# Feed-forward first pass with both parts of x side by side in one matmul, and its epilogue spread over ScalarE, VectorE and GpSimd

## The chip, the cores and the metric

The kernel runs on one core of one Trainium2 chip. The metric is device time in microseconds, the median of several runs.

## The reference

Two layers of an encoder on 256 tokens of width 1024 in float32. Each layer has two feed-forward halves (FFNs), one before and one after the mixers, so the FFN below runs four times in the kernel:

```python
def swiglu(x, w1, w3, w2):
    return (jax.nn.silu(x @ w1) * (x @ w3)) @ w2          # w1, w3: 1024 x 2816, w2: 2816 x 1024

for i in range(2):
    x = x + 0.5 * swiglu(rms_norm(x, norm_ffn1[i]), ffn1_w1[i], ffn1_w3[i], ffn1_w2[i])
    ...   # h = rms_norm(x); RWKV-7, conformer convolution and latent attention, gated, merged, @ w_o, added to x
    x = x + 0.5 * swiglu(rms_norm(x, norm_ffn2[i]), ffn2_w1[i], ffn2_w3[i], ffn2_w2[i])
```

## The kernel before

Features lie on the 128 partitions and tokens in the free dimension. Every product is taken in three parts: a weight w and an activation x are each split into a rounded high part and a rest, and w_hi x_hi + w_hi x_lo + w_lo x_hi is summed. The weights come as one stream of tiles of 128 x 1024 (512 KB): SyncE loads a tile, ScalarE rounds it to `whi`, VectorE takes the rest `wlo`, and TensorE uses it; each of the three stages has three slots. An FFN is 66 such tiles: in the first pass (44 tiles) tiles 2j and 2j+1 give chunk j of x @ w1 and x @ w3, side by side in one PSUM bank; in the second pass (22 tiles) the gated chunks `gg` are multiplied by w2, with `gg`'s high and low parts side by side as one moving operand of 512 columns. The norm's root is not applied to x: VectorE multiplies the products by it as it takes them out of PSUM ("scaled"), then come sigmoid (ScalarE), two products (VectorE), rounding (ScalarE) and the rest (VectorE). The norm's sums are ready only after the second pair of tiles, so the root and chunk 0 are worked on there. Each engine works in program order, so these steps are interleaved with the rounding of the next weight tiles.

Of the kernel before, what the change touches and what calls it, by code (L numbers as in the profile page):

```python
# [30 lines left out]
P = 128  # L31
# [34 lines left out]
T_END = T_FFN2 + 3 * NFF  # L66
NORM_BANK = 6
RAW, HL = 3, 3
FFN_BANKS = 6
TILES = -(-T_END // RAW) * RAW  # L70

DOWN_ENDS = [((c + 1) * NFF - 1) // KC for c in range(KC)]
# [170 lines left out]
def program(nc, x, pos, stream, vecs, cst_in, msk_in, lora, wuq_in, wukv_in, out, known):  # L243
    ctx = ExitStack()
    with ctx:
# [61 lines left out]
        ang = view(F1, 4, S)  # L307
        g_s, g_f = view(F1 + 6 * S, 2, S), view(F1 + 8 * S, 2, S)
        pos_i = view(F1 + 10 * S, S)

        lat = view(M0, QC + KVC, S)
        rope_in = view(M0 + 5 * S, S)
# [14 lines left out]
        rn8 = view(MB + 7 * Q1, 2, S)  # L327
        wuq = view(MB + 7 * Q1 + 2 * S, QC, H * QK)
        W2 = MB + 7 * Q1 + 2 * S + QC * H * QK
        assert F1 + 11 * S <= MB + 7 * Q1 + 2 * S  # L330
        wukv = view(W2, KVC, H * (NOPE + 64))
        mx = view(W2 + 2048, 2, 4)
        cv_tmp = view(W2 + 2048 + 8, 2, S)
# [116 lines left out]
        @block.gpsimd  # L450
        def _(pool):
            pool.dma_start(vec_t[:, :], vecs[0]).then_inc(vec_in, 16)
            nc.gpsimd.memset(zero_b[:, :], 0.0).then_inc(zeros_set, 1)
            nc.gpsimd.memset(vfirst[:, :, :], 0.0).then_inc(zeros_set, 1)

            def first_norm(base):
                for c in range(1, KC - 1):
                    pool.wait_ge(first_squares, base * KC + (c + 1))
                    if c > 1:
                        pool.wait_ge(first_sums, base * (KC - 2) + (c - 1))  # L460
                    settled(pool)
                    nc.gpsimd.tensor_tensor(fsq[:, 0, :], fsq[:, 0, :], fsq[:, c, :], ALU.add).then_inc(first_sums, 1)  # L462

            def norm(i):
                for c in range(1, KC - 1):
                    pool.wait_ge(*act.at(("squares", i, c)))
                    if c > 1:
                        pool.wait_ge(*poo.at(("sums", i, c - 1)))
                    settled(pool)
                    nc.gpsimd.tensor_tensor(fsq[:, 0, :], fsq[:, 0, :], fsq[:, c, :], ALU.add)\  # L470
                        .then_inc(*poo.mark(("sums", i, c)))

            first_norm(0)
            pool.dma_start(msk[:, :], msk_in).then_inc(masks_in, 16)
            loop, L = layers(pool)
            pool.wait_ge(*vec.at(("g lo", 0, 2)))
            settled(pool)
            pool.dma_start(pos_i.bitcast(mybir.dt.int32), pos).then_inc(pos_in, 16)
            pool.dma_start(lo_w[:, :, :], lora[L]).then_inc(lora_in, 16)
            pool.dma_start(wuq, wuq_in[L]).then_inc(uk_in, 16)  # L480
            pool.dma_start(wukv, wukv_in[L]).then_inc(uk_in, 16)
            norm(1)
            pool.wait_ge(*vec.at(("rstd", 1)))
            settled(pool)
            for c in range(KC):
                nc.gpsimd.tensor_tensor(fsq[:, c, :], xT[:, c, :], rstd[:, 1, :], ALU.mult)\
                    .then_inc(*poo.mark(("x normed", c)))
            pool.wait_ge(*vec.at(("h lo", KC - 1)))
            settled(pool)
            nc.gpsimd.memset(upad[:, :, 0:HALF], 0.0).then_inc(*poo.mark("pad left"))  # L490
            nc.gpsimd.memset(upad[:, :, HALF + S:], 0.0).then_inc(*poo.mark("pad right"))
            for c in range(2, 4):
                pool.wait_ge(*vec.at(("glu", c)))
                if c == 2:
                    pool.wait_ge(vec_in, L * 16 + 16)
                settled(pool)
                for t in range(TAPS):
                    w = vv("cv_w", c * TAPS + t)
                    src = upad[:, c, t:t + S]
                    if t == 0:  # L500
                        if c == 2:
                            pool.wait_ge(*poo.at("pad left"))
                            pool.wait_ge(*poo.at("pad right"))
                            settled(pool)
                        nc.gpsimd.tensor_scalar(cvo[:, c, :], src, w, vv("cv_b", c), ALU.mult, ALU.add)\
                            .then_inc(*poo.mark(("conv", c, 0)))
                    else:
                        nc.gpsimd.tensor_scalar(cv_tmp[:, t % 2, :], src, w, None, ALU.mult)\  # L508
                            .then_inc(*poo.mark(("tap", c, t)))
                        pool.wait_ge(*poo.at(("tap", c, t)))  # L510
                        nc.gpsimd.tensor_tensor(cvo[:, c, :], cvo[:, c, :], cv_tmp[:, t % 2, :], ALU.add)\  # L511
                            .then_inc(*poo.mark(("conv", c, t)))
            norm(2)
            pool.wait_ge(*vec.at(("hx lo", 2, KC - 1)))
            pool.dma_start(vec_t[:, :], vecs[L + 1]).then_inc(vec_in, 16)
            first_norm(L + 1)
            loop.__exit__(None, None, None)
            pool.wait_ge(masks_in, 16)
            pool.wait_ge(pos_in, DEPTH * 16)
            pool.wait_ge(vec_in, (DEPTH + 1) * 16)  # L520
            pool.wait_ge(lora_in, DEPTH * 16)
            pool.wait_ge(uk_in, DEPTH * 32)
# [3 lines left out]
        def _(pe):  # L526
            TE = nc.tensor

            def products(o, wh, wl, hi, lo, first, last, **kw):
                TE.matmul(o, wh, hi, start=first, stop=False, **kw)  # L530
                TE.matmul(o, wh, lo, start=False, stop=False, **kw)  # L531
                return TE.matmul(o, wl, hi, start=False, stop=last, **kw)  # L532

            def col_tile(n, slot, o, hi, lo):

# [37 lines left out]

            def ffn(f, tile0):
                t0 = L * TILES + tile0
                first_tiles((lambda k: (first_lo, L * KC + (k + 1))) if f == 0 else (lambda k: vec.at(("hx lo", 2, k))),
                            hx_hi, hx_lo,
                            [(t0 + e, (tile0 + e) % HL, bank[0][:, e * S:(e + 1) * S], e == 0) for e in range(2)])
                for j in range(1, NFF):
                    if j >= FFN_BANKS:  # L580
                        pe.wait_ge(*vec.at(("ab", f, j - FFN_BANKS)))
                    for e in range(2):
                        n = 2 * j + e
                        col_tile(t0 + n, (tile0 + n) % HL, bank[j % FFN_BANKS][:, e * S:(e + 1) * S], hx_hi, hx_lo)
                    if j == 1:
                        norm(2 * f)
                for b in range(KC * NFF):
# [6 lines left out]
                    elif j == 0 and m >= 2:  # L594
                        pe.wait_ge(*vec.at(("residual", f, m - 2)))
                    o, slot = bank[6 + m % 2], (tile0 + n) % HL
                    TE.matmul(o[:, :], whi[:, slot, w], gg[:, j, :, :], start=j == 0, stop=False, skip_group_check=True)  # L597
                    last = TE.matmul(o[:, 0:S], wlo[:, slot, w], gg[:, j, 0, :], start=False, stop=j == NFF - 1,  # L598
                                     skip_group_check=True)
                    if b % KC == KC - 1:  # L600
                        last.then_inc(tile_used, 1)
                    elif j == NFF - 1:
# [432 lines left out]
        def _(sc):  # L1035
# [42 lines left out]

            def ffn(f, tile0):
                def sig(j):  # L1080
                    sc.wait_ge(*vec.at(("ab", f, j)))
                    SE.activation(g_s[:, j % 2, :], ab[:, j % 3, 0, :], ACT.Sigmoid).then_inc(*act.mark(("sig", f, j)))

                def g_round(j):
                    sc.wait_ge(*vec.at(("glu", f, j)))
                    SE.copy(gg[:, j, 0, :], g_f[:, j % 2, :]).then_inc(*act.mark(("g hi", f, j)))

                for j in range(NFF):
                    hi(L, tile0 + 2 * j + HL)
                    if j > 1:  # L1090
                        sig(j - 1)
                    hi(L, tile0 + 2 * j + 1 + HL)
                    if j == 1:
                        root(2 * f)
                        sig(0)
                    if j:
                        g_round(j - 1)
                sig(NFF - 1)
                g_round(NFF - 1)
                for n in range(NFF):  # L1100
# [247 lines left out]
        def _(ve):  # L1348
# [84 lines left out]
                yield  # L1433

            def ffn(f, tile0):
                def scaled(j):
                    used(tile0 + 2 * j + 1)
                    TT(ab[:, j % 3, :, :], bank[j % FFN_BANKS].rearrange("p (i t) -> p i t", i=2),
                       rstd[:, 1:2, :].broadcast_to([P, 2, S]), ALU.mult).then_inc(*vec.mark(("ab", f, j)))

                def glu(j):
                    ve.wait_ge(*act.at(("sig", f, j)))
# [7 lines left out]
                        .then_inc(*vec.mark(("g lo", f, j)))  # L1450

                for j in range(NFF):
                    if j > 1:
                        scaled(j - 1)
                    lo(L, tile0 + 2 * j + HL)
                    if j > 1:
                        glu(j - 1)
                    lo(L, tile0 + 2 * j + 1 + HL)
                    if j == 1:
                        root(2 * f)  # L1460
                        scaled(0)
                        glu(0)
                    if j:
                        g_rest(j - 1)
                scaled(NFF - 1)
                glu(NFF - 1)
                g_rest(NFF - 1)
                rope = angles() if f == 0 else iter(())
# [545 lines left out]
```

## Time and profile before

| | |
|---|---|
| median of 3 runs | 1854.79 us (1851.65 to 1859.36) |
| profiled execution | 1848.6 us, its span 1846.8 us |
| TensorE matmul busy | 1659.1 us, 90% |
| VectorE busy | 1261.2 us, 68% |
| ScalarE busy | 763.6 us, 41% |
| GpSimd busy | 326.2 us, 18% |
| chain that ended last | PE 70%, DVE 14%, issue 8%, ACT 5%, DMA 3% |
| of it by line | L530, L531, L532 13% each; L597 9%; L598 4% |
| first matmul of L597 (second pass of the first FFN) | 147.1 us |
| granted TensorE clock, mean | 0.947 |

The span is one profiled execution; busy times are sums over it, and the chain is followed back from the last instruction. L530 to L532 are the three products of a weight chunk in a helper that all first-pass tiles and most projections use; L597 and L598 are the second pass.

### The profile page before, as it was taken

Reading aid. Unit: us, or ns where it says so; the run is one execution under the profiler, and the core shown is the slowest. Engines: PE = TensorE matmul, PEld = TensorE weight load, DVE = VectorE, ACT = ScalarE, POOL = GpSimd, SP = SyncE. Lnnn points to the kernel's source line nnn. Section 1 sums busy time; section 2 is a strip of 40 time slices with the busy share of each in tenths; the row PEclk is TensorE's granted clock in tenths of the full one; section 3 lists DMA queues with packets and bytes.
Section 4 is the critical chain, followed back from the end, with each engine's and each line's share of the span. In section 5 each row is a group of like instructions: output and inputs, shape, how many; then the busy total and the mean of one; then the engine's idle time right before and its main releaser. Section 6 shows DMA issues by size and latency. Waiting matters only on the chain.

```text
span 1846.8 us, 43724 instructions
## 1 busy us (share of the span) xinstructions
PE 1659.1 (90%) x17089; PEld 1529.1 (83%) x17089; DVE 1261.2 (68%) x1780; ACT 763.6 (41%) x1153; POOL 326.2 (18%) x324
## 2 busy tenths in 40 slices
PE   6999999768888989999999999986688888899999
PEld 6999877657877969999889989765578778799997
DVE  5677746888747466777666777388976475667776
ACT  5444642226214125544444456423451231355444
POOL 1000209980000001000000002299600000010001
PEclk9999999788988999999999999998889889999999
DMA  5755522211202024555556554221121020245555
GB/s 191 258 183 186 170 91 69 69 58 69 82 26 69 27 67 162 182 184 177 194 197 228 184 184 171 69 81 67 59 76 53 25 81 26 92 152 192 183 185 194
DMA packets 62928, 231.51 MB, mean 125 GB/s; under 512 B 7025, under 2 KB 8049, under 8 KB 61841
## 3 DMA queue, kind: packets, MB, share of 16 engines
q1 hardware_dynamic: 61488, 221.34, 35.2%
q0 software_dynamic: 1248, 7.46, 1.1%
q8 instruction: 140, 2.29, 0.5%
q14 instruction: 52, 0.42, 0.1%
HBM read 228.02 MB, written 1.05 MB: 124 GB/s over the span
## 4 chain that ended last, share of the span: by engine, by line
PE 70%; DVE 14%; issue 8%; ACT 5%; DMA 3%; DVEq 0%; ACTq 0%; SPq 0%; POOLq 0%
PE banks L530 13%; PE banks L531 13%; PE banks L532 13%; PE banks L597 9%; PE banks L598 4%; DMA raw<-in_stream 2%; DVE wlo L1355 2%; ACT whi L1042 2%; PE banks L898 2%; PE banks L896 2%; PE banks L887 1%; PE banks L706 1%; PE banks L836 1%; DVE arena L1796 1%; DVE arena L1627 1%
## 5 line engine op out<-in xcount | busy, mean ns | idle before, releaser
L1355 DVE TENSOR_TENSOR wlo<-raw,whi 128x1024 fp32r<-128x1024 f32 x417 | 514.1, 1236 | 377.5 <-ACT whi L1042 376.3
L1042 ACT CAST whi<-raw 128x1024 fp32r<-128x1024 f32 x417 | 435.7, 1048 | 434.0 <-PE banks L532 292.8
L530 PE MATMUL banks<-hx,whi 128*128 128x256 f32 x1696 | 491.0, 290 | 51.6 <-DVE wlo L1355 17.8
L531 PE MATMUL banks<-hx,whi 128*128 128x256 f32 x1696 | 485.6, 286 | 0.0
L532 PE MATMUL banks<-hx,wlo 128*128 128x256 f32 x1696 | 485.4, 286 | 0.0
L530 PEld LDWEIGHTS banks<-hx,whi 128*128 128x128 f32 x1696 | 331.2, 195 | 57.4 <-issue 23.5
L531 PEld LDWEIGHTS banks<-hx,whi 128*128 128x128 f32 x1696 | 331.6, 196 | 0.2
L532 PEld LDWEIGHTS banks<-hx,wlo 128*128 128x128 f32 x1696 | 331.3, 195 | 0.0
L530 PE MATMUL banks<-h,whi 128*128 128x256 f32 x896 | 282.7, 316 | 19.3 <-DVE wlo L1355 9.0
L531 PE MATMUL banks<-h,whi 128*128 128x256 f32 x896 | 269.2, 300 | 0.0
L532 PE MATMUL banks<-h,wlo 128*128 128x256 f32 x896 | 268.6, 300 | 0.0
L597 PE MATMUL banks<-gg,whi 128*128 128x512 f32 x704 | 244.3, 392 | 0.0
L530 PEld LDWEIGHTS banks<-h,whi 128*128 128x128 f32 x896 | 188.3, 210 | 34.4 <-issue 11.3
L598 PE MATMUL banks<-gg,wlo 128*128 128x256 f32 x704 | 196.8, 280 | 0.0
L531 PEld LDWEIGHTS banks<-h,whi 128*128 128x128 f32 x896 | 188.7, 211 | 2.5 <-issue 2.4
L470 POOL TENSOR_TENSOR arena<-arena 128x256 f32<-128x256 f32 x24 | 21.9, 913 | 951.4 <-ACT arena L1070 951.4
L532 PEld LDWEIGHTS banks<-h,wlo 128*128 128x128 f32 x896 | 188.1, 210 | 0.0
L597 PEld LDWEIGHTS banks<-gg,whi 128*128 128x128 f32 x704 | 132.2, 188 | 29.0
L508 POOL TENSOR_SCALAR arena<-arena,vec_t 128x256 f32<-128x256 f32 x120 | 144.7, 1206 | 0.0
L598 PEld LDWEIGHTS banks<-gg,wlo 128*128 128x128 f32 x704 | 132.2, 188 | 0.0
L511 POOL TENSOR_TENSOR arena<-arena 128x256 f32<-128x256 f32 x120 | 117.0, 975 | 10.0
L462 POOL TENSOR_TENSOR arena<-arena 128x256 f32<-128x256 f32 x18 | 15.8, 876 | 366.9 <-ACT arena L1065 353.6
(272 smaller groups left out, 2159.0 us busy)
## 6 DMA issues: line engine op xcount, KB each, us to landing
raw<-in_stream SPq DMA_DIRECT2D x417, 512.0 KB, 3.5
arena<-in_wuq POOLq DMA_DIRECT2D x2, 1152.0 KB, 9.9
lo_w<-in_lora POOLq DMA_DIRECT2D x2, 1024.0 KB, 6.5
arena<-in_wukv POOLq DMA_DIRECT2D x2, 1024.0 KB, 13.2
xT<-in_x SPq DMA_DIRECT2D x1, 1024.0 KB, 4.9
out<-xT SPq DMA_DIRECT2D x8, 128.0 KB, 2.5
consts<-in_cst SPq DMA_DIRECT2D x1, 578.5 KB, 8.4
vec_t<-in_vecs POOLq DMA_DIRECT2D x3, 112.0 KB, 3.7
```

Of the source, the lines that this page charges most:

```text
L470: nc.gpsimd.tensor_tensor(fsq[:, 0, :], fsq[:, 0, :], fsq[:, c, :], ALU.add)\
L508: nc.gpsimd.tensor_scalar(cv_tmp[:, t % 2, :], src, w, None, ALU.mult)\
L511: nc.gpsimd.tensor_tensor(cvo[:, c, :], cvo[:, c, :], cv_tmp[:, t % 2, :], ALU.add)\
L530: TE.matmul(o, wh, hi, start=first, stop=False, **kw)
L531: TE.matmul(o, wh, lo, start=False, stop=False, **kw)
L532: return TE.matmul(o, wl, hi, start=False, stop=last, **kw)
L597: TE.matmul(o[:, :], whi[:, slot, w], gg[:, j, :, :], start=j == 0, stop=False, skip_group_check=True)
L598: last = TE.matmul(o[:, 0:S], wlo[:, slot, w], gg[:, j, 0, :], start=False, stop=j == NFF - 1, skip_group_check=True)
L896: TE.matmul(bank[3 * q + 1][e, o], mn[e, 1, 4 * q + x, t, :], zz[e, 4 * q + x, t, :], start=True, stop=True)
L898: m = TE.matmul(bank[3 * q + 2][e, o], zz[e, 4 * q + x, t, :], mn[e, 1, 4 * q + x, t, :], start=True, stop=True)
L1042: SE.copy(whi[:, m % HL, :], raw[:, m % RAW, :]).then_inc(hi_ready, 1)
L1355: TT(wlo[:, m % HL, :], raw[:, m % RAW, :], whi[:, m % HL, :].bitcast(F), ALU.subtract)\
```

## The change

In the first pass the two products with `whi` become one matmul of 512 columns (x_hi and x_lo side by side), as the second pass has it; a tile's output takes a whole bank, so six banks hold three pairs of tiles instead of six. The halves of a bank must then be added: ScalarE copies the two low halves of a pair (2 x 256 columns) to SBUF, VectorE adds the high halves from PSUM, and GpSimd multiplies the pair by the norm's root in SBUF. The three loads that GpSimd issues in the first FFN wait for chunk 1 instead of chunk 2.

```diff
--- before.py
+++ after.py
@@ -66,7 +66,7 @@
 T_END = T_FFN2 + 3 * NFF
 NORM_BANK = 6
 RAW, HL = 3, 3
-FFN_BANKS = 6
+FFN_SLOTS = 3
 TILES = -(-T_END // RAW) * RAW
 
 DOWN_ENDS = [((c + 1) * NFF - 1) // KC for c in range(KC)]
@@ -307,6 +307,7 @@
         ang = view(F1, 4, S)
         g_s, g_f = view(F1 + 6 * S, 2, S), view(F1 + 8 * S, 2, S)
         pos_i = view(F1 + 10 * S, S)
+        low = view(F1 + 11 * S, 2, S)
 
         lat = view(M0, QC + KVC, S)
         rope_in = view(M0 + 5 * S, S)
@@ -327,7 +328,7 @@
         rn8 = view(MB + 7 * Q1, 2, S)
         wuq = view(MB + 7 * Q1 + 2 * S, QC, H * QK)
         W2 = MB + 7 * Q1 + 2 * S + QC * H * QK
-        assert F1 + 11 * S <= MB + 7 * Q1 + 2 * S
+        assert F1 + 13 * S <= MB + 7 * Q1 + 2 * S
         wukv = view(W2, KVC, H * (NOPE + 64))
         mx = view(W2 + 2048, 2, 4)
         cv_tmp = view(W2 + 2048 + 8, 2, S)
@@ -470,15 +471,27 @@
                     nc.gpsimd.tensor_tensor(fsq[:, 0, :], fsq[:, 0, :], fsq[:, c, :], ALU.add)\
                         .then_inc(*poo.mark(("sums", i, c)))
 
+            def scaled(f, j):
+
+                pool.wait_ge(*vec.at(("summed", f, j) if j else ("rstd", 2 * f)))
+                settled(pool)
+                nc.gpsimd.tensor_tensor(ab[:, j % 3, :, :], ab[:, j % 3, :, :],
+                                        rstd[:, 1:2, :].broadcast_to([P, 2, S]), ALU.mult)\
+                    .then_inc(*poo.mark(("ab", f, j)))
+
             first_norm(0)
             pool.dma_start(msk[:, :], msk_in).then_inc(masks_in, 16)
             loop, L = layers(pool)
-            pool.wait_ge(*vec.at(("g lo", 0, 2)))
+            for j in range(3):
+                scaled(0, j)
+            pool.wait_ge(*vec.at(("g lo", 0, 1)))
             settled(pool)
             pool.dma_start(pos_i.bitcast(mybir.dt.int32), pos).then_inc(pos_in, 16)
             pool.dma_start(lo_w[:, :, :], lora[L]).then_inc(lora_in, 16)
             pool.dma_start(wuq, wuq_in[L]).then_inc(uk_in, 16)
             pool.dma_start(wukv, wukv_in[L]).then_inc(uk_in, 16)
+            for j in range(3, NFF):
+                scaled(0, j)
             norm(1)
             pool.wait_ge(*vec.at(("rstd", 1)))
             settled(pool)
@@ -513,6 +526,8 @@
             norm(2)
             pool.wait_ge(*vec.at(("hx lo", 2, KC - 1)))
             pool.dma_start(vec_t[:, :], vecs[L + 1]).then_inc(vec_in, 16)
+            for j in range(NFF):
+                scaled(1, j)
             first_norm(L + 1)
             loop.__exit__(None, None, None)
             pool.wait_ge(masks_in, 16)
@@ -530,6 +545,11 @@
                 TE.matmul(o, wh, hi, start=first, stop=False, **kw)
                 TE.matmul(o, wh, lo, start=False, stop=False, **kw)
                 return TE.matmul(o, wl, hi, start=False, stop=last, **kw)
+
+            def parts(o, wh, wl, both, first, last):
+
+                TE.matmul(o, wh, both, start=first, stop=False, skip_group_check=True)
+                return TE.matmul(o[:, 0:S], wl, both[:, 0, :], start=False, stop=last, skip_group_check=True)
 
             def col_tile(n, slot, o, hi, lo):
 
@@ -573,15 +593,26 @@
 
             def ffn(f, tile0):
                 t0 = L * TILES + tile0
-                first_tiles((lambda k: (first_lo, L * KC + (k + 1))) if f == 0 else (lambda k: vec.at(("hx lo", 2, k))),
-                            hx_hi, hx_lo,
-                            [(t0 + e, (tile0 + e) % HL, bank[0][:, e * S:(e + 1) * S], e == 0) for e in range(2)])
+                for n in range(2):
+                    pe.wait_ge(lo_ready, t0 + n + 1 + RAW)
+                for k in range(KC):
+                    pe.wait_ge(*((first_lo, L * KC + (k + 1)) if f == 0 else vec.at(("hx lo", 2, k))))
+                    for n in range(2):
+                        slot, w = (tile0 + n) % HL, slice(k * P, (k + 1) * P)
+                        last = parts(bank[n], whi[:, slot, w], wlo[:, slot, w], hx[:, k, :, :], k == 0, k == KC - 1)
+                        if k == KC - 1:
+                            last.then_inc(tile_used, 1)
                 for j in range(1, NFF):
-                    if j >= FFN_BANKS:
-                        pe.wait_ge(*vec.at(("ab", f, j - FFN_BANKS)))
-                    for e in range(2):
-                        n = 2 * j + e
-                        col_tile(t0 + n, (tile0 + n) % HL, bank[j % FFN_BANKS][:, e * S:(e + 1) * S], hx_hi, hx_lo)
+                    if j >= FFN_SLOTS:
+                        pe.wait_ge(*vec.at(("summed", f, j - FFN_SLOTS)))
+                    for n in range(2 * j, 2 * j + 2):
+                        pe.wait_ge(lo_ready, t0 + n + 1 + RAW)
+                        slot = (tile0 + n) % HL
+                        for k in range(KC):
+                            w = slice(k * P, (k + 1) * P)
+                            last = parts(bank[n % (2 * FFN_SLOTS)], whi[:, slot, w], wlo[:, slot, w], hx[:, k, :, :],
+                                         k == 0, k == KC - 1)
+                        last.then_inc(tile_used, 1)
                     if j == 1:
                         norm(2 * f)
                 for b in range(KC * NFF):
@@ -594,9 +625,7 @@
                     elif j == 0 and m >= 2:
                         pe.wait_ge(*vec.at(("residual", f, m - 2)))
                     o, slot = bank[6 + m % 2], (tile0 + n) % HL
-                    TE.matmul(o[:, :], whi[:, slot, w], gg[:, j, :, :], start=j == 0, stop=False, skip_group_check=True)
-                    last = TE.matmul(o[:, 0:S], wlo[:, slot, w], gg[:, j, 0, :], start=False, stop=j == NFF - 1,
-                                     skip_group_check=True)
+                    last = parts(o, whi[:, slot, w], wlo[:, slot, w], gg[:, j, :, :], j == 0, j == NFF - 1)
                     if b % KC == KC - 1:
                         last.then_inc(tile_used, 1)
                     elif j == NFF - 1:
@@ -1078,14 +1107,23 @@
 
             def ffn(f, tile0):
                 def sig(j):
-                    sc.wait_ge(*vec.at(("ab", f, j)))
+                    sc.wait_ge(*poo.at(("ab", f, j)))
                     SE.activation(g_s[:, j % 2, :], ab[:, j % 3, 0, :], ACT.Sigmoid).then_inc(*act.mark(("sig", f, j)))
+
+                def low_half(j):
+                    if j:
+                        sc.wait_ge(*vec.at(("summed", f, j - 1)))
+                    used(tile0 + 2 * j + 1)
+                    SE.copy(low, banks[:, 2 * (j % FFN_SLOTS):2 * (j % FFN_SLOTS) + 2, S:2 * S])\
+                        .then_inc(*act.mark(("low", f, j)))
 
                 def g_round(j):
                     sc.wait_ge(*vec.at(("glu", f, j)))
                     SE.copy(gg[:, j, 0, :], g_f[:, j % 2, :]).then_inc(*act.mark(("g hi", f, j)))
 
                 for j in range(NFF):
+                    if j:
+                        low_half(j - 1)
                     hi(L, tile0 + 2 * j + HL)
                     if j > 1:
                         sig(j - 1)
@@ -1095,6 +1133,7 @@
                         sig(0)
                     if j:
                         g_round(j - 1)
+                low_half(NFF - 1)
                 sig(NFF - 1)
                 g_round(NFF - 1)
                 for n in range(NFF):
@@ -1433,10 +1472,10 @@
                 yield
 
             def ffn(f, tile0):
-                def scaled(j):
-                    used(tile0 + 2 * j + 1)
-                    TT(ab[:, j % 3, :, :], bank[j % FFN_BANKS].rearrange("p (i t) -> p i t", i=2),
-                       rstd[:, 1:2, :].broadcast_to([P, 2, S]), ALU.mult).then_inc(*vec.mark(("ab", f, j)))
+                def summed(j):
+                    ve.wait_ge(*act.at(("low", f, j)))
+                    TT(ab[:, j % 3, :, :], banks[:, 2 * (j % FFN_SLOTS):2 * (j % FFN_SLOTS) + 2, 0:S], low, ALU.add)\
+                        .then_inc(*vec.mark(("summed", f, j)))
 
                 def glu(j):
                     ve.wait_ge(*act.at(("sig", f, j)))
@@ -1450,19 +1489,18 @@
                         .then_inc(*vec.mark(("g lo", f, j)))
 
                 for j in range(NFF):
-                    if j > 1:
-                        scaled(j - 1)
+                    if j > 0:
+                        summed(j - 1)
                     lo(L, tile0 + 2 * j + HL)
                     if j > 1:
                         glu(j - 1)
                     lo(L, tile0 + 2 * j + 1 + HL)
                     if j == 1:
                         root(2 * f)
-                        scaled(0)
                         glu(0)
                     if j:
                         g_rest(j - 1)
-                scaled(NFF - 1)
+                summed(NFF - 1)
                 glu(NFF - 1)
                 g_rest(NFF - 1)
                 rope = angles() if f == 0 else iter(())
```

## Rows read from the trace of the kernel before

**Rows 1.** Windows: stretch, length, busy (instructions) by engine, PEclk, DMA share, GB/s.
```profile
34.00:40.00 6.00, 5.12 (x42) 4.92 (x42) 4.94 (x10) 3.14 (x6) 0.00 (x0) 1.00 0.16 61
...
66.00:126.00 60.00, 60.00 (x502) 60.00 (x502) 44.26 (x65) 29.07 (x43) 0.00 (x0) 1.00 0.57 192
...
154.50:200.00 45.50, 45.50 (x265) 40.08 (x264) 35.53 (x54) 24.65 (x32) 4.21 (x5) 1.00 0.60 195
```

**Rows 2.** Timeline of VectorE where the passes meet: start, us, what, idle before.
```profile
149.95 0.69 DVE L1438 TENSOR_TENSOR arena<-banks,arena 128x512 f32<-128x512 f32 x1
...
152.48 0.43 DVE L1449 TENSOR_TENSOR gg<-arena,gg 128x256 fp32r<-128x256 f32 x1 [0.47 <-ACT gg L1086]
153.43 2.36 DVE L1355 TENSOR_TENSOR wlo<-raw,whi 128x1024 fp32r<-128x1024 f32 x2 [0.53 <-ACT whi L1042]
```

**Rows 3.** Groups by line: busy us, mean ns of one, idle before and its releasers.
```profile
L470 POOL TENSOR_TENSOR arena<-arena 128x256 f32<-128x256 f32 x24 | 21.9, 913 | 951.4 <-ACT arena L1070 951.4
...
L1317 ACT ACTIVATE arena<-banks 128x512 f32<-128x512 f32 x8 | 4.8, 598 | 2.8 <-PE banks L923 2.8
```

## The prediction

> TensorE bounds the FFN. In steady first pass it is busy all of 60 us for 502 matmuls, 0.120 us each, so a weight chunk of three takes 0.359 us; the second pass, whose pairs have the very shapes that the change brings (512 and 256 columns), takes 45.5 us for 265, so 0.343 us a chunk [rows 1]. The columns stay the same; one matmul's fixed cost goes. Over 4 x 44 x 8 = 1408 chunks the difference of 0.0135 to 0.015 us gives 19 to 21 us at most, some 4.9 us per FFN.
>
> Not all of it arrives. At the start of an FFN, tiles are short because the root comes late (TensorE 5.12 of 6 us busy between 34 and 40 [rows 1]) and, in the first FFN of a layer, because GpSimd's loads share the DMA; there a faster TensorE only waits. I count 16 of 44 tiles in those two FFNs, which leaves 3 us each.
>
> The chain of a chunk grows: VectorE's 0.69 us [rows 2] becomes a ScalarE copy of 0.60 us, an add of about 0.69 us and a GpSimd product of 2 x 0.913 us or a little more [rows 3], in all about 2 us or more longer, since the copy mostly runs while VectorE is at a weight tile. In steady state this is hidden in a pair's 5.5 us. It shows twice in each FFN: behind the root (about 1.5 us where DMA doesn't hide it) and where the passes meet. There chunk 21 was ready at 152.9 us [rows 2] and was wanted 21 x 0.345 us after 147.1, at 154.4; now it comes near 155, and the weight tile behind it, done at 154.6 before [rows 2], near 156.5 where 155.5 is wanted: 1 to 1.5 us lost. So the first FFNs gain about 1.7 us each, the second about 2 us each, 7 to 8 us in all, and I forecast slightly faster, 1847 us.
>
> It ends slower if GpSimd's pass takes well over 2 us while VectorE uses the same memory, or GpSimd's issuing of loads holds chunk 3 back: 4 us more per FFN would give 1863 us.
>
> The range is 1838 to 1858 us. Chances: faster by over 0.5% 0.39, within 0.5% 0.49, slower by over 0.5% 0.12.

## The result, and the profile after

The changed kernel takes 1890.45 us (median; 1886.87 to 1891.05), the kernel before 1854.6 us. The ratio is 1.019, with a 95% interval from 1.017 to 1.021: slower by some 36 us, where 1847 us was forecast.

The page of the changed kernel, its groups by line (busy us, mean ns of one, idle before and its releasers). L551 and L552 are the new pair of matmuls, L478 is GpSimd's product, L1111 the sigmoid, L1482 the first gated product:

```profile
span 1889.0 us, 41524 instructions
...
PE 1670.4 (88%) x15681; PEld 1458.2 (77%) x15681; DVE 1268.1 (67%) x1780; ACT 805.3 (43%) x1241; POOL 500.1 (26%) x412
...
PE 51%; DVE 17%; issue 13%; ACT 9%; POOL 7%; DMA 2%; DVEq 1%; ACTq 0%; POOLq 0%; SPq 0%
...
L551 PE MATMUL banks<-hx,whi 128*128 128x512 f32 x1408 | 510.4, 405 | 30.9 <-DVE wlo L1394 30.1
...
L478 POOL TENSOR_TENSOR arena<-arena 128x512 f32<-128x512 f32 x88 | 172.7, 1963 | 380.6 <-DVE arena L1477 321.7
...
L551 PE MATMUL banks<-gg,whi 128*128 128x512 f32 x704 | 247.9, 396 | 12.2 <-DVE gg L1488 10.4
...
L1111 ACT ACTIVATE arena<-arena 128x256 f32<-128x256 f32 x88 | 36.7, 417 | 218.5 <-POOL arena L478 218.5
L1482 DVE TENSOR_TENSOR arena<-arena 128x256 f32<-128x256 f32 x88 | 37.3, 424 | 134.9 <-ACT arena L1111 134.9
```

TensorE still looks busy for 88% of the span, but its share of the chain that ended last fell from 70% to 51%, and GpSimd, which was not on the chain before, has 7% of it. ScalarE waits 218.5 us for GpSimd and VectorE 134.9 us for ScalarE. The second pass, which waited for nothing before, now waits 10.4 us for the last gated chunk.

The same stretch of steady first pass as in [rows 1], in the windows of the changed kernel (stretch, length, busy time and instructions of TensorE's matmuls, its weight loads, VectorE, ScalarE and GpSimd, granted clock, DMA share, GB/s):

```profile
66.00:126.00 60.00, 59.78 (x330) 49.90 (x329) 41.82 (x61) 31.99 (x50) 22.33 (x11) 1.00 0.53 183
```

330 matmuls in 60 us are 165 chunks, 0.364 us each. Before, 502 matmuls were 167 chunks, 0.359 us each. The starts of the matmuls say it more exactly: a pair of tiles, 16 chunks, takes 5.87 us in this stretch and took 5.76 us before. So even here, with one matmul fewer per chunk, no time was gained. TensorE looks busy all the same, because the records of its matmuls overlap; a delay shows in their starts, which mostly lie 0.35 us apart for matmuls of 512 columns, but not here:

```profile
93.15 0.40 PE L551 MATMUL banks<-hx,whi 128*128 128x512 f32 x1
93.39 0.28 PE L552 MATMUL banks<-hx,wlo 128*128 128x256 f32 x1
93.72 0.50 PE L551 MATMUL banks<-hx,whi 128*128 128x512 f32 x1
```

The chain of work that ended last says why. The columns are start, us, and what the chain runs through; this is the changed kernel from 88.9 us:

```profile
88.91 2.11 POOL arena L478
91.04 0.04 ACT arena L1111
...
91.37 1.04 ACT whi L1071
92.43 0.06 DVE wlo L1394
...
93.58 0.42 DVE gg L1488
94.00 0.61 DVE arena L1477
94.65 0.10 issue
94.78 2.11 POOL arena L478
```

There is no TensorE in it at all, and it closes on itself. From one product of GpSimd to the next it takes 94.78 - 88.91 = 5.87 us: 2.13 for the product, 0.33 for the sigmoid, 1.06 for rounding a weight tile, 1.15 for that tile's rest, 0.42 for the rest of the gated chunk, 0.78 for the add and the hand-over. All but the first are the steps that the two engines take in program order. In the kernel before, the same stretch of the chain was TensorE's matmuls and nothing else, in pieces like this one:

```profile
88.31 0.12 PE banks L530
```

GpSimd's product beside VectorE's work (timeline: start, us, what, idle before). First a steady pair, then the last product of the first FFN, beside which VectorE does nothing:

```profile
88.04 0.68 DVE L1477 TENSOR_TENSOR arena<-banks,arena 128x512 f32<-128x512 f32 x1
88.64 1.22 DVE L1394 TENSOR_TENSOR wlo<-raw,whi 128x1024 fp32r<-128x1024 f32 x1
91.49 0.42 DVE L1482 TENSOR_TENSOR arena<-arena 128x256 f32<-128x256 f32 x1 [1.63 <-ACT arena L1111]
...
88.91 2.10 POOL L478 TENSOR_TENSOR arena<-arena 128x512 f32<-128x512 f32 x1 [3.77 <-DVE arena L1477]
...
159.34 1.28 POOL L478 TENSOR_TENSOR arena<-arena 128x512 f32<-128x512 f32 x1 [3.77 <-DVE arena L1477]
```

The same instruction takes 1.28 us alone and 2.10 us when VectorE's weight rest is under way. That rest ends at 89.86, and GpSimd ends 1.15 us later: all but 0.13 us of its 1.28 us came after VectorE was done.

Behind the root of the first FFN, the changed kernel's timelines of GpSimd, ScalarE, VectorE and TensorE:

```profile
34.26 1.28 POOL L478 TENSOR_TENSOR arena<-arena 128x512 f32<-128x512 f32 x1 [11.72 <-DVE arena L1425]
35.58 0.42 ACT L1111 ACTIVATE arena<-arena 128x256 f32<-128x256 f32 x1 [2.00 <-POOL arena L478]
38.74 1.26 POOL L478 TENSOR_TENSOR arena<-arena 128x512 f32<-128x512 f32 x1 [3.20 <-DVE arena L1477]
38.82 2.27 DVE L1394 TENSOR_TENSOR wlo<-raw,whi 128x1024 fp32r<-128x1024 f32 x1 [0.25 <-ACT whi L1071]
41.14 0.79 PE L551 MATMUL banks<-hx,whi 128*128 128x512 f32 x1 [2.74 <-DVE wlo L1394]
```

ScalarE and VectorE work off all of chunk 0 here before they turn to the next weight tile. GpSimd's product stands in that line, and its second one holds up the rest of the tile that TensorE needs: 2.27 us instead of 1.22. TensorE waits 2.74 us.

Where the passes meet in the first FFN, the changed kernel's timeline of VectorE and TensorE:

```profile
152.60 0.68 DVE L1477 TENSOR_TENSOR arena<-banks,arena 128x512 f32<-128x512 f32 x1
...
158.48 0.68 DVE L1477 TENSOR_TENSOR arena<-banks,arena 128x512 f32<-128x512 f32 x1
...
162.46 0.43 DVE L1488 TENSOR_TENSOR gg<-arena,gg 128x256 fp32r<-128x256 f32 x1 [0.47 <-ACT gg L1122]
...
162.94 0.50 PE L551 MATMUL banks<-gg,whi 128*128 128x512 f32 x1 [2.59 <-DVE gg L1488]
```

And its windows there, and of the first FFN's start (columns as in [rows 1]):

```profile
161.00:164.00 3.00, 1.06 (x5) 0.93 (x6) 1.87 (x4) 2.05 (x4) 0.00 (x0) 0.91 0.03 12
164.00:167.00 3.00, 3.00 (x10) 2.30 (x10) 2.97 (x5) 1.77 (x3) 0.00 (x0) 0.52 0.32 106
167.00:170.00 3.00, 3.00 (x19) 2.62 (x19) 1.79 (x5) 1.47 (x3) 0.00 (x0) 1.00 0.87 288
...
38.00:44.00 6.00, 3.26 (x12) 2.56 (x11) 5.71 (x8) 3.97 (x6) 1.26 (x1) 0.72 0.25 89
```

The second pass begins at 152.5 us. The add of the last chunk but one runs only then, and the last gated chunk is ready at 162.9, 10.4 us into the second pass; before it was 5.7 us (147.2 to 152.9 [rows 2]). TensorE waits 2.59 us, and behind the wait the granted clock is 0.52 for three microseconds, in which it does 10 matmuls where the next window has 19. Behind the root, TensorE is busy for 3.26 us of six, at a clock of 0.72; before, no stretch behind the root looked like this (5.12 of 6 us between 34 and 40, at 1.00 [rows 1]).

The spans of all four FFNs, read from the first and last matmuls of each pass (for the second FFN of a layer, from the last matmul before it), in us:

| | first passes | sum | second passes | sum |
|---|---|---|---|---|
| before | 131.5, 128.2, 132.3, 128.2 | 520.2 | 60.7 each | 242.8 |
| changed | 136.6, 131.2, 137.1, 130.8 | 535.7 | 65.6, 64.7, 64.7, 64.6 | 259.6 |

So 15.5 us were lost in the first passes and 16.8 us in the second ones, 32.3 us. The two profiled executions themselves lie 1889.0 - 1846.8 = 42.2 us apart, the medians 36.

Where in the first passes it was lost shows when each is cut behind its eighth pair of tiles (here from a pass's own first matmul to that of the ninth pair, and from there to the second pass):

| | first 8 pairs | sum | other 14 pairs | sum |
|---|---|---|---|---|
| before | 50.90, 47.15, 51.61, 47.15 | 196.8 | 80.64 each | 322.6 |
| changed | 54.28, 49.87, 56.35, 49.84 | 210.3 | 82.25, 80.98, 80.73, 80.57 | 324.5 |

The starts lost 13.5 us. In the steady part the change gained nothing and lost 1.9 us.

### The profile page after: what moved, and what is told of

It reads as the page before. It is cut to its first block, busy times and chain, and to the rows that moved or that the text cites. A ratio compares the mean times of both kernels' runs of the same rounds, so it can differ in the third digit from the quotient of the medians.

```text
span 1889.0 us, 41524 instructions
## 1 busy us (share of the span) xinstructions
PE 1670.4 (88%) x15681; PEld 1458.2 (77%) x15681; DVE 1268.1 (67%) x1780; ACT 805.3 (43%) x1241; POOL 500.1 (26%) x412
## 4 chain that ended last, share of the span: by engine, by line
PE 51%; DVE 17%; issue 13%; ACT 9%; POOL 7%; DMA 2%; DVEq 1%; ACTq 0%; POOLq 0%; SPq 0%
PE banks L551 12%; POOL arena L478 7%; PE banks L552 6%; ACT whi L1071 6%; PE banks L545 5%; PE banks L547 5%; PE banks L546 5%; DVE wlo L1394 3%; PE banks L927 2%; DVE arena L1477 2%; DMA raw<-in_stream 2%; PE banks L925 2%; DVE gg L1488 1%; PE banks L865 1%; PE banks L916 1%
## 5 line engine op out<-in xcount | busy, mean ns | idle before, releaser
L1394 DVE TENSOR_TENSOR wlo<-raw,whi 128x1024 fp32r<-128x1024 f32 x417 | 519.5, 1249 | 272.1 <-ACT whi L1071 266.7
L551 PE MATMUL banks<-hx,whi 128*128 128x512 f32 x1408 | 510.4, 405 | 30.9 <-DVE wlo L1394 30.1
L1071 ACT CAST whi<-raw 128x1024 fp32r<-128x1024 f32 x417 | 434.7, 1046 | 220.0 <-PE banks L552 123.5
L552 PE MATMUL banks<-hx,wlo 128*128 128x256 f32 x1408 | 398.3, 283 | 0.0
L551 PEld LDWEIGHTS banks<-hx,whi 128*128 128x128 f32 x1408 | 269.3, 191 | 106.4 <-DVE wlo L1394 30.1
L478 POOL TENSOR_TENSOR arena<-arena 128x512 f32<-128x512 f32 x88 | 172.7, 1963 | 380.6 <-DVE arena L1477 321.7
L552 PEld LDWEIGHTS banks<-hx,wlo 128*128 128x128 f32 x1408 | 270.7, 192 | 0.1
L551 PE MATMUL banks<-gg,whi 128*128 128x512 f32 x704 | 247.9, 396 | 12.2 <-DVE gg L1488 10.4
L471 POOL TENSOR_TENSOR arena<-arena 128x256 f32<-128x256 f32 x24 | 21.8, 910 | 756.3 <-ACT arena L1099 756.3
L552 PE MATMUL banks<-gg,wlo 128*128 128x256 f32 x704 | 197.4, 280 | 0.0
L551 PEld LDWEIGHTS banks<-gg,whi 128*128 128x128 f32 x704 | 132.8, 189 | 46.1 <-DVE gg L1488 11.6
L552 PEld LDWEIGHTS banks<-gg,wlo 128*128 128x128 f32 x704 | 132.9, 189 | 0.0
L1111 ACT ACTIVATE arena<-arena 128x256 f32<-128x256 f32 x88 | 36.7, 417 | 218.5 <-POOL arena L478 218.5
L1482 DVE TENSOR_TENSOR arena<-arena 128x256 f32<-128x256 f32 x88 | 37.3, 424 | 134.9 <-ACT arena L1111 134.9
L545 PE MATMUL banks<-hx,whi 128*128 128x256 f32 x288 | 88.6, 308 | 39.6 <-DVE arena L1602 18.0
```

The source lines that it names most:

```text
L478: nc.gpsimd.tensor_tensor(ab[:, j % 3, :, :], ab[:, j % 3, :, :], rstd[:, 1:2, :].broadcast_to([P, 2, S]), ALU.mult)\
L551: TE.matmul(o, wh, both, start=first, stop=False, skip_group_check=True)
L552: return TE.matmul(o[:, 0:S], wl, both[:, 0, :], start=False, stop=last, skip_group_check=True)
L1071: SE.copy(whi[:, m % HL, :], raw[:, m % RAW, :]).then_inc(hi_ready, 1)
L1394: TT(wlo[:, m % HL, :], raw[:, m % RAW, :], whi[:, m % HL, :].bitcast(F), ALU.subtract)\
```

## The experiments

### VectorE multiplies by the root itself

```diff
+                def scaled(j):
+                    ve.wait_ge(*vec.at(("summed", f, j)))
+                    TT(ab[:, j % 3, :, :], ab[:, j % 3, :, :], rstd[:, 1:2, :].broadcast_to([P, 2, S]), ALU.mult)\
+                        .then_inc(*vec.mark(("ab", f, j)))
...
                         summed(j - 1)
+                    if j > 1:
+                        scaled(j - 1)
```

GpSimd's products go. The shared right-hand side, the whole banks and ScalarE's copy stay.

> The changed kernel, but VectorE multiplies by the root itself, in SBUF, right behind its add; GpSimd takes no part. Theory (the ring): with the change the pairs of the first pass follow each other every 5.87 us, not the 5.53 us that the matmuls need, because each step waits for the one before in a ring over three engines: GpSimd's product 2.10, sigmoid 0.33 to 0.42, rounding of a weight tile 1.04, its rest 1.14, rest of the gated chunk 0.33, add 0.6, and 0.2 to GpSimd again. Without GpSimd the ring is about 2.3 - 0.7 = 1.6 us shorter, near 4.3 us, so pairs come every 5.53 us; the second pass takes its 60.7 us again and no wait for the last gated chunk is left; 1838 to 1850 us in all. Rival (the matmul side: whole banks, only three pairs of them, the copy of the low halves on ScalarE, the shared right-hand side): nothing of that is undone, so the time stays above 1880 us and the pitch near 5.87 us.

Measured: 1845.97 us, ratio 0.997 (0.995 to 0.999). First passes 133.5, 126.9, 131.3 and 124.9 us, second passes 60.8, 60.7, 60.7 and 60.7 us. The timeline of VectorE:

```profile
100.83 0.68 DVE L1463 TENSOR_TENSOR arena<-banks,arena 128x512 f32<-128x512 f32 x1
101.55 0.69 DVE L1468 TENSOR_TENSOR arena<-arena 128x512 f32<-128x512 f32 x1
...
105.02 1.22 DVE L1380 TENSOR_TENSOR wlo<-raw,whi 128x1024 fp32r<-128x1024 f32 x1 [0.81 <-ACT whi L1057]
...
106.49 0.68 DVE L1463 TENSOR_TENSOR arena<-banks,arena 128x512 f32<-128x512 f32 x1
```

Its windows:

```profile
66.00:126.00 60.00, 60.00 (x342) 51.99 (x341) 51.95 (x77) 35.50 (x54) 0.00 (x0) 1.00 0.56 194
```

Putting GpSimd's product on VectorE gives back all of the loss, though VectorE then works 51.95 us of the 60. The matmul side is acquitted. One number of the expectation was off here: pairs come every 106.49 - 100.83 = 5.66 us, not 5.53, with TensorE busy throughout. In the last FFN of the same run they came every 5.55 us. The first FFN's first pass is still 2.0 us longer than before the change: without GpSimd's products its loads start at 41.65 us instead of 46.11, and TensorE then waits 3.87 us for a weight tile.

### GpSimd's product alone, in the kernel before

```diff
                     used(tile0 + 2 * j + 1)
-                    TT(ab[:, j % 3, :, :], bank[j % FFN_BANKS].rearrange("p (i t) -> p i t", i=2),
-                       rstd[:, 1:2, :].broadcast_to([P, 2, S]), ALU.mult).then_inc(*vec.mark(("ab", f, j)))
+                    V.tensor_copy(ab[:, j % 3, :, :], bank[j % FFN_BANKS].rearrange("p (i t) -> p i t", i=2))\
+                        .then_inc(*vec.mark(("copied", f, j)))
```

GpSimd multiplies by the root, with the code of the change; its loads wait for chunk 1, as in the change. VectorE's pass over PSUM becomes a copy.

> The kernel before with its three matmuls of 256 columns and six banks of pairs, but VectorE only copies the products out of PSUM and GpSimd multiplies them by the root. Theory (the ring): the ring is the same as with the whole change, since the ScalarE copy isn't on it, so pairs come every 5.87 us against 5.76 us for the matmuls; with the later start and the wait where the passes meet the time is 1875 to 1893 us. Rival (the matmul side): nothing of it is in this kernel, so it takes 1850 to 1862 us.

Measured: 1890.53 us, ratio 1.021 (1.018 to 1.024). First passes 137.1, 131.8, 137.8 and 131.8 us, second passes 66.2, 66.2, 65.3 and 66.2 us. The timeline of GpSimd:

```profile
95.25 2.10 POOL L477 TENSOR_TENSOR arena<-arena 128x512 f32<-128x512 f32 x1 [3.76 <-DVE arena L1452]
101.12 2.11 POOL L477 TENSOR_TENSOR arena<-arena 128x512 f32<-128x512 f32 x1 [3.77 <-DVE arena L1452]
106.99 2.11 POOL L477 TENSOR_TENSOR arena<-arena 128x512 f32<-128x512 f32 x1 [3.77 <-DVE arena L1452]
```

Its windows:

```profile
66.00:126.00 60.00, 60.00 (x501) 60.00 (x501) 42.29 (x61) 27.19 (x40) 22.34 (x11) 1.00 0.55 183
```

With nothing of the matmul side changed, the whole loss is there, and GpSimd's products come every 5.87 us, as in the change. This pitch is thus set by the ring and not by how the matmuls are cut. But TensorE did not follow it in this stretch: it did 501 matmuls in 60 us, as before the change (502), a pair in 5.76 us, on weight tiles that lay ready. In the other three FFNs its pairs did come every 5.87 us, from the fifth or the eighth pair on. Cut as above, the first eight pairs took 210.1 us in all (196.8 before), the other 14 took 327.6 (322.6) and the second passes 264.0 (242.7). So the ring's pitch is the small part of the loss here too, 5.0 us; the starts have 13.3 us and the second passes 21.3.

### The change with the gate taken up one pair later

```diff
                     if j > 1:
-                        glu(j - 1)
+                        glu(j - 2)
...
-                    if j:
-                        g_rest(j - 1)
+                    if j > 1:
+                        g_rest(j - 2)
```

ScalarE's sigmoid and rounding move in the same way; two chunks are left over behind the last pair.

> The changed kernel with all its work, GpSimd's product included, but ScalarE and VectorE take up the sigmoid, the gated products, their rounding and their rest one pair later, so that nobody waits for GpSimd in program order; only behind the last pair two chunks are left over. Theory (the ring, that is the waiting in program order): GpSimd's product still takes up to 2.1 us beside VectorE, but pairs come every 5.53 us; the end of the first pass still loses 1 to 1.5 us per FFN; 1843 to 1857 us in all. Rival (contention: GpSimd and VectorE hold each other up in SBUF, and that alone costs the time): the overlap is as large as before, pairs stay near 5.87 us and the time is above 1878 us.

Measured: 1843.08 us, ratio 0.994 (0.993 to 0.996). First passes 129.2, 123.4, 127.7 and 123.5 us, second passes 62.1, 62.1, 62.1 and 62.0 us. The timelines of GpSimd and VectorE, and of TensorE where the passes meet:

```profile
97.09 1.29 POOL L478 TENSOR_TENSOR arena<-arena 128x512 f32<-128x512 f32 x1 [4.16 <-DVE arena L1478]
102.76 1.29 POOL L478 TENSOR_TENSOR arena<-arena 128x512 f32<-128x512 f32 x1 [4.37 <-DVE arena L1478]
...
97.58 1.89 DVE L1395 TENSOR_TENSOR wlo<-raw,whi 128x1024 fp32r<-128x1024 f32 x1 [0.67 <-ACT whi L1071]
...
100.42 1.22 DVE L1395 TENSOR_TENSOR wlo<-raw,whi 128x1024 fp32r<-128x1024 f32 x1 [0.16 <-ACT whi L1071]
...
152.20 0.50 PE L551 MATMUL banks<-gg,whi 128*128 128x512 f32 x1 [0.41 <-DVE gg L1489]
153.95 0.50 PE L551 MATMUL banks<-gg,whi 128*128 128x512 f32 x1 [0.44 <-DVE wlo L1395]
```

All of the change's work is done, GpSimd's included, and the two engines still hold each other up: now GpSimd comes first, and VectorE's weight rest takes 1.89 us instead of 1.22. But the pitch is 102.76 - 97.09 = 5.67 us, the pace of the matmuls. The first eight pairs took 189.5 us in all, the other 14 took 313.7: 20.8 and 10.8 us less than with the change as it stands. TensorE has no wait behind the root any more. So neither the work nor the contention costs this time by itself; the waiting in program order does. Whether it would have cost as much without the contention is not shown, since here the two engines meet in another order and GpSimd's product in these rows takes 1.29 us.

## Why the prediction was wrong

**The main cause.** GpSimd's product by the norm's root was put in line with the steps of three engines that each work in program order. VectorE adds a pair, GpSimd scales it, ScalarE takes its sigmoid and only then rounds the next weight tile, VectorE takes that tile's rest and the gated chunk's rest and only then adds the next pair. This cost time in three places. At the starts of the four first passes TensorE waited 2.5 to 2.7 us for a weight tile behind the root, and the first eight pairs of tiles took 13.5 us more in all. Where the passes meet it waited 2.6 us for the last gated chunk, and the four second passes took 16.8 us more. In between, the steps close to a ring: one turn takes 5.87 us (2.13 + 0.33 + 1.06 + 1.15 + 0.42 + 0.78), and the matmuls of a pair take 5.55 or 5.65 us with the change and 5.76 us without, so the gain was lost and 1.9 us with it.

Three kernels show that it is the product and where it stands. With GpSimd's product alone put into the kernel before, that kernel took 1890.53 us. With everything of the change but that product, which VectorE did instead, the time was 1845.97 us. With the whole change, but sigmoid and gate taken up one pair later, it was 1843.08 us. The kernel before took 1854.4 us beside them, and the change as it stands 1890.45.

**Right: what bounds the kernel, and that the chain grows.** The forecast put the first pass on TensorE, which the chain of waits before bears out. It also said that a chunk's way out of PSUM gets longer by about 2 us and that this shows behind the root and where the passes meet. Both places were right, and the amount was far too small at both. The way that it named to a slower kernel, at 1863 us, was a product of well over 2 us beside VectorE, or loads that hold chunk 3 back. That is not what happened: the product took 2.10 us there, hardly over the 2 x 0.913 us of the sum, and GpSimd, its loads issued, stood waiting 1.66 us for chunk 3 in the first FFN. The kernel took 1890 us by the line in which the product stands.

**The step that failed: "in steady state this is hidden in a pair's 5.5 us".** The forecast compared one step of 2 us with the pitch. It had to add up all that stands between two starts of that step. ScalarE's next rounding stands behind the sigmoid in its program, and VectorE's next add behind the rest of that very tile; so the product is not beside these steps but in line with them. In the first FFN the chain before was matmuls only in this stretch; after, it goes 88.91 to 94.78 us without one. The last 14 pairs of the four first passes took 324.5 us against 322.6 before, and 313.7 with the gate one pair later: the waiting in this part cost 10.8 us, nearly all of it gain that did not come. TensorE does not feel the ring at once, since it first uses up weight tiles that lie ready: in the second FFN its pairs came every 5.55 us from the sixth to the eleventh and every 5.87 us from the thirteenth on. In the kernel before with GpSimd's product alone, the first FFN's steady pairs stayed at 5.76 us although the products came every 5.87 us.

**The first term that was too small: behind the root.** The forecast gave it about 1.5 us per FFN, less where the loads hide it. The first eight pairs took 3.4, 2.7, 4.7 and 2.7 us more than before, although their matmuls are shorter. All of chunk 0 is worked off there in line, with GpSimd's product in it, before the next weight tile is rounded, and the product of chunk 1 then held up that tile's rest on VectorE (2.27 us instead of 1.22). TensorE waited 2.74 us, and the granted clock fell to 0.50 from 41 to 44 us. The wait in this place was 1.22 us at the most with the product on VectorE, and there was none with the gate one pair later. In the first FFN of each layer part of the loss came some pairs later, when GpSimd's loads shared the DMA: in the third FFN TensorE waited 3.20 us for a weight tile there, where it had waited 0.34 and 0.63 us before, though ScalarE's longest wait for a tile's data was no longer (4.82 us, before 5.22). That TensorE had fewer tiles lying ready when it came to this place is the likely reason; it was not tried by itself.

**The second term that was too small: where the passes meet.** The forecast gave it 1 to 1.5 us per FFN. It was 3.9 to 4.9 us (second passes of 64.6 to 65.6 us against 60.7). The forecast started the last chunk at the time of the kernel before. But in the ring VectorE is always late: the add of the last chunk but one ran 0.1 us after the first pass's last matmul, where its counterpart had run 3 us ahead of it (144.19 against 147.2). The last gated chunk came 10.4 us into the second pass, after 5.7 us before, and TensorE waited 2.6 us for it in every FFN. In the first one the granted clock then fell from its upper level, 2.4 GHz, to about its lower, 1.2 GHz (0.52), over 164 to 167 us, and 10 matmuls went where 19 go at 1.00. The Trainium skill, "TensorE: Matmul & The Clock Gate", Part 1, says that idleness puts this clock to half; the trace agrees, and shows it in one of the four second passes, with 65.6 us there against 64.6 to 64.7, while the same wait left the clock at 1.00 in the other three. With the gate one pair later the waits were 0.41 and 0.44 us and the second passes 62.1 us.

**The term of the matmul that goes.** The forecast took 0.0135 to 0.015 us per chunk, 19 to 21 us in all, from the second pass (0.343 us a chunk). With the gate one pair later, where the steady first pass is unhindered, the last 14 pairs of a first pass took 77.65 us in the second FFN of each layer, against 80.64 before: 0.0133 us per chunk, the size that was forecast. In the first FFN of each layer they took 79.1 to 79.3 us, 0.006 to 0.007 us per chunk. A pair takes 5.55 us in the one and 5.65 in the other, with the same shapes; why was not tried.

**What contention did.** GpSimd's product took 1.28 us with VectorE idle and 2.10 us with VectorE's weight rest in front of it; in the other order the rest took 1.89 us instead of 1.22. Whoever comes second does nearly all of its work after the first is done: 1.15 of 1.28 us, and 1.09 of 1.22 us. The Trainium skill, "SBUF — State Buffer", section "SBUF: two separate sides", calls the port pair that the two share an exclusive lock, held by whoever starts first, for a VectorE instruction with two SBUF inputs against a GpSimd one that reads SBUF; the trace agrees in both orders, but for that 0.13 us. The overlap made the ring 2.10 - 1.28 = 0.82 us longer. Without it a turn would come to 5.87 - 0.82 = 5.05 us by this estimate, below the 5.55 us of the matmuls, so it may be what tipped the ring over; that is argued and no run took the overlap away. It is not enough by itself: with the gate one pair later the overlap was still there, and the kernel was fast.

**What is left.** The two profiled executions lie 42.2 us apart, and the FFNs account for 32.3 us of it. The stretches between the two FFNs of a layer took 535.4 us each with the change and 530.9 and 530.1 before, 9.8 us in all. But they also took 535.3 and 533.3 us in the run with the gate one pair later, which was faster than before. These stretches are not touched, and their spread is not put down to the change; the profiled execution before was also some 6 us below the median of its kernel, which is why the medians are only 36 us apart.

## What to carry to other kernels

When a step is moved to another engine, add up everything between two starts of that step, along each engine's program order and through the other engines, and compare the sum with the pitch of the bottleneck; a step that is short beside the pitch can still be in line with all the others. Do the same sum for the first and the last round of the loop, where nothing lies ready to cover the delay; most of the loss was there. If the sum is too long, take up the consumer one round later instead of making steps shorter, and mind what this leaves over at the end of the loop. A price for an instruction on GpSimd holds only with what VectorE does at that moment: here 1.28 or 2.10 us.

## What was unexpected of the hardware

The pair of matmuls of 512 and 256 columns came at two paces that each hold for many pairs on end: a pair of tiles in 5.55 us or in 5.65 us, 0.347 or 0.353 us a chunk, at a granted clock of 1.00 and without a wait. Which of them it is differs between the FFNs of one run. A wait of TensorE of 2.6 us halved its granted clock in one second pass and left it at 1.00 in the three others. GpSimd's product of 128 x 512 took 1.28 us where twice a product of 128 x 256 (0.913 us) had been expected, so its price alone was overestimated, and VectorE's overlap undid that.
